# Ten of sixteen row-tile transposes of a mixer moved from TensorE to transposing DMAs

### What does this kernel compute?

```python
def rms_norm(x, g):
    x32 = x.astype(jnp.float32)
    y = x32 * lax.rsqrt(jnp.mean(x32 * x32, axis=-1, keepdims=True) + EPS)
    return y.astype(x.dtype) * g

def swiglu(h, w_gate, w_up, w_down):
    return (jax.nn.silu(h @ w_gate) * (h @ w_up)) @ w_down

def hybrid_mixer(h, w_in, b_in, sinks_a, rel_bias_b, g_grp_a, g_grp_b, w_out, b_out):
    proj = h @ w_in + b_in
    qa, ka, va, qb, kb, vb = jnp.split(proj, SPLITS, axis=-1)
    ...  # A: 8 heads, 2 chunks back, sinks, ALiBi; B: 8 heads, 8 chunks back, learned bias
    y = jnp.concatenate([rms_norm(oa, g_grp_a), rms_norm(ob, g_grp_b)], axis=-1)
    return y @ w_out + b_out

def sandwich(x, y_fn, g_pre, g_post, shift, scale, gate, weight):
    h = rms_norm(x, g_pre) * (1.0 + scale[:, None, :]) + shift[:, None, :]
    y = rms_norm(y_fn(h), g_post)
    return x + weight * gate[:, None, :] * y

x = sandwich(x, ffn1, g_pre_ffn1, g_post_ffn1, mod[:, 0], mod[:, 1], mod[:, 2], 0.5)
x = sandwich(x, mixer, g_pre_mix, g_post_mix, mod[:, 3], mod[:, 4], mod[:, 5], 1.0)
x = sandwich(x, ffn2, g_pre_ffn2, g_post_ffn2, mod[:, 6], mod[:, 7], mod[:, 8], 0.5)
```

### Which lines change?

Per mixer, seven of eight `turn` groups (tiles 0 to 6) and three of eight `back` groups (tiles 4 to 6) are replaced by transposing DMAs that SyncE issues in an order of its own from the plan (`oflip`, `bflip`). The group weight is multiplied into the rows of `WOUT` by eight VectorE instructions per mixer (`wog`), and `oht` becomes a copy for the one tile that is left. The next block's rows get two buffers of their own (`HB`), and the loads of `KAP` to `VBP` move into SyncE's plan. With other steps in it, the plan gives other orders on all engines.

```diff
+    HB = sb("HB", [128, 2, 1024], BF16)
...
-    XBUF = [XHB[:, 0, 0:1024], XHB[:, 1, 0:1024], YB[:], SG1B]
+    XBUF = [XHB[:, 0, 0:1024], XHB[:, 1, 0:1024], YB[:], SG1B, HB[:, 0, :], HB[:, 1, :]]
+    OFLIP = [(0, 1, 2, 3, 4, 5, 6), (0, 1, 2, 3, 4, 5, 6)]
+    HFLIP = [(4, 5, 6), (4, 5, 6)]
...
-        return hf == 1 and s < 2 and t < TPH - 1
+        return t in HFLIP[hf] if s == 2 else hf == 1 and s < 2 and t < TPH - 1
 
     def xbuf_of(s, t):
-        return t % 2 if s else 2 + t % 2
+        return (2, 0, 4)[s] + t % 2
...
-                step("dve", ("fin", m), 2.6, [("pv", first[m + 1] - 1), ("back", m - 2) if m >= 2 else None], 0)
+                step("dve", ("fin", m), 2.6, [("pv", first[m + 1] - 1)] + ([("oadd", m - 2)] if m >= 2 else []), 0)
                 step("dve", ("onsq", m), 1.5, [("fin", m)], 1)
                 step("pool", ("onroot", m), 1.1, [("onsq", m)], 0)
-                step("dve", ("scale", m), 1.05, [("onroot", m), ("turn", m - 1) if m else None], 0)
-                step("pe", ("turn", m), 0.46, [("scale", m)], 0, 1)
-                step("dve", ("oht", m), 1.25, [("turn", m)], 0, 0, ("turn", m))
+                by_pe = m not in OFLIP[hf]
+                free = None if not m else ("turn" if m - 1 not in OFLIP[hf] else "oflip", m - 1)
+                step("dve", ("scale", m), 1.05, [("onroot", m), free], 0)
+                if by_pe:
+                    step("pe", ("turn", m), 0.46, [("scale", m)], 0, 1)
+                    step("dve", ("oht", m), 1.1, [("turn", m)], 0, 0, ("turn", m))
+                else:
+                    step("sp", ("oflip", m), 4.5, [("scale", m)], 0)
                 for hh in range(2):
-                    step("pe", ("out", m, hh), 1.95, [("oht", m)], 0, 1)
+                    step("pe", ("out", m, hh), 1.95, [("oht" if by_pe else "oflip", m), ("wog", 7)], 0, 1)
                     step("act", ("osq", m, hh), 0.82, [("out", m, hh)], 0)
                     step("dve", ("ogate", m, hh), 0.72, [("osq", m, hh)], 0, 0, ("out", m, hh))
                 step("pool", ("oroot", m), 1.4, [("osq", m, 1)], 0)
                 step("dve", ("oadd", m), 1.3, [("ogate", m, 1), ("oroot", m)], 0)
                 step("act", ("fsq", m), 1.28, [("oadd", m)], 1)
                 step("pool", ("froot", m), 1.1, [("fsq", m)], 0)
-                step("dve", ("pre", m), 0.78, [("froot", m)], 0)
-                step("pe", ("back", m), 0.46, [("pre", m)], 0, 2)
-                step("act", ("mod_a", m), 1.85, [("back", m)], 0, 0, ("back", m, "a"))
-                step("dve", ("mod_d", m), 1.38, [("back", m)], 0, 0, ("back", m, "d"))
+                free = None if m < 2 else ("bflip" if m - 2 in HFLIP[hf] else "back", m - 2)
+                step("dve", ("pre", m), 0.78, [("froot", m), free], 0)
+                if m not in HFLIP[hf]:
+                    step("pe", ("back", m), 0.46, [("pre", m)], 0, 2)
+                    step("act", ("mod_a", m), 1.85, [("back", m)], 0, 0, ("back", m, "a"))
+                    step("dve", ("mod_d", m), 1.38, [("back", m)], 0, 0, ("back", m, "d"))
+                else:
+                    step("sp", ("bflip", m), 4.5, [("pre", m)], 0)
+                    step("act", ("mod_a", m), 1.85, [("bflip", m)], 0)
+                    step("dve", ("mod_d", m), 0.9, [("bflip", m)], 0)
+            for k in range(8):
+                step("dve", ("wog", k), 0.6, [("exp", 4)], 2)
+            if hf == 0:
+                step("sp", ("kv", 0), 0.6, [("evac", 4, 0, 1)], 3)
+                step("sp", ("kv", 1), 0.6, [("evac", 2, g, 1) for g in range(4)], 3)
+                step("sp", ("kv", 2), 0.6, [("evac", "va", 6, 7)], 3)
+                step("sp", ("kv", 3), 0.6, [("evac", "vb", 7)], 3)
...
         def out_proj(hf, m, hh, bank):
-            w.wait_ge(*at("wo%d" % hh, hf))
-            w.wait_ge(*at("oht", hf, m))
+            w.wait_ge(*at("wog", hf))
+            w.wait_ge(*at("oflip" if m in OFLIP[hf] else "oht", hf, m))
             claim(bank)
             for k in range(8):
                 e.matmul(PS[bank][:], lhsT=HT[:, k, m * 128:(m + 1) * 128], rhs=WOUT[:, hh, k, :], start=(k == 0), stop=False)
...
                 elif kind == "oht":
                     w.wait_ge(*at("oturned", hf, m))
-                    e.tensor_tensor(out=HT[:, :, m * 128:(m + 1) * 128],
-                                    in0=PSB[:, mix.bank["turn", m][0], :].rearrange("p (k t) -> p k t", t=128),
-                                    in1=COLB[:, 61:69].unsqueeze(2).broadcast_to([128, 8, 128]),
-                                    op=ALU.mult).then_inc(*done("oht", hf, m))
+                    e.tensor_copy(out=HT[:, :, m * 128:(m + 1) * 128],
+                                  in_=PSB[:, mix.bank["turn", m][0], :].rearrange("p (k t) -> p k t",
+                                                                                  t=128)).then_inc(*done("oht", hf, m))
+                elif kind == "wog":
+                    for hh in range(2):
+                        w.wait_ge(*at("wo%d" % hh, hf))
+                    ins = e.tensor_scalar(out=WOUT[:, :, m, :], in0=WOUT[:, :, m, :], scalar1=COLB[:, 61 + m:62 + m],
+                                          scalar2=None, op0=ALU.mult)
+                    if m == 7:
+                        ins.then_inc(*done("wog", hf))
...
                 elif kind == "pre":
-                    scale(hf, 2, m, X[:, m, :], m % 2)
+                    if m >= 2:
+                        w.wait_ge(*at(*turned(hf, 2, m - 2)))
+                    scale(hf, 2, m, X[:, m, :], xbuf_of(2, m))
                 elif kind == "mod_d":
-                    mod(hf, 2, m, mix.bank["back", m][0])
...
+        def mixer(hf):
+            for name in PLAN[hf].order["sp"]:
+                kind, m = name
+                if kind == "oflip":
+                    w.wait_ge(*at("oscaled", hf, m))
+                    e.dma_start_transpose(out=HT[:, :, m * 128:(m + 1) * 128], in_=YB[:]).then_inc(*landed("oflip", hf, m))
+                elif kind == "bflip":
+                    w.wait_ge(*at("scaled", hf, 2, m))
+                    e.dma_start_transpose(out=HT[:, :, m * 128:(m + 1) * 128],
+                                          in_=XBUF[xbuf_of(2, m)]).then_inc(*landed(*turned(hf, 2, m)))
+                elif m == 0:
+                    w.wait_ge(*at(*evac(0, 4, 0, 1)))
+                    e.dma_start(out=KAP[:], in_=KAT[:, 512:1024]).then_inc(*landed("kv0"))
+                elif m == 1:
+                    for j in range(4):
+                        w.wait_ge(*at(*evac(0, 2, j, 1)))
+                    w.wait_ge(*at("dot", 8, 1, 3))
+                    e.dma_start(out=KBP[:], in_=KBT[:, :, 512:1024]).then_inc(*landed("kv1"))
+                elif m == 2:
+                    w.wait_ge(*at("vones", 0))
+                    w.wait_ge(*at("va", 0, 7))
+                    e.dma_start(out=VAP[:], in_=VA[:, 4:8, :]).then_inc(*landed("kv2"))
+                elif m == 3:
+                    w.wait_ge(*at("vb", 0, 7))
+                    e.dma_start(out=VBP[:], in_=VB[:, 4:8, :]).then_inc(*landed("kv3"))
...
                 gg_store(2)
-                w.wait_ge(*at(*evac(0, 4, 0, 1)))
-                e.dma_start(out=KAP[:], in_=KAT[:, 512:1024]).then_inc(*landed("kv0"))
-                for j in range(4):
-                    w.wait_ge(*at(*evac(0, 2, j, 1)))
-                w.wait_ge(*at("dot", 8, 1, 3))
-                e.dma_start(out=KBP[:], in_=KBT[:, :, 512:1024]).then_inc(*landed("kv1"))
-                w.wait_ge(*at("vones", 0))
-                w.wait_ge(*at("va", 0, 7))
-                e.dma_start(out=VAP[:], in_=VA[:, 4:8, :]).then_inc(*landed("kv2"))
-                w.wait_ge(*at("vb", 0, 7))
-                e.dma_start(out=VBP[:], in_=VB[:, 4:8, :]).then_inc(*landed("kv3"))
+            mixer(hf)
```

More of the change, by code:

```diff
@@ L316, in __init__ @@
                 holder[i] = s
-            self.todo = {e: [] for e in ("pe", "act", "dve", "pool", "dma")}
+            self.todo = {e: [] for e in ("pe", "act", "dve", "pool", "dma", "sp")}
             self.info = {}
@@ L417, in run @@
             free_at = {e: 0.0 for e in self.todo}
-            hop = {"pe": 0.28, "act": 0.12, "dve": 0.12, "pool": 0.12, "dma": 1.5}
+            hop = {"pe": 0.28, "act": 0.12, "dve": 0.12, "pool": 0.12, "dma": 1.5, "sp": 0.12}
             pool = {b: 0.0 for b in range(5)}
@@ L478, in run @@
                         kind = "fill" if name in self.fills else name[0]
-                        if engine in ("pe", "pool", "dma") and kind in seen and kind in ("score", "pv", "fill", "part", "load", "wd", "landed", "turn", "out", "back"):
+                        if engine in ("pe", "pool", "dma", "sp") and kind in seen and kind in ("score", "pv", "fill", "part", "load", "wd", "landed", "turn", "out", "back", "oflip", "bflip", "wog"):
                             continue
@@ L868, in mixer @@
                 elif kind == "back":
```

(17 more changed lines are left out.)

### What does the profiler show before the change?

The page is one execution under the profiler, slowest core; times in us unless marked ns, Lnnn a source line. Parts: engine busy times, 40 slices in busy tenths (PEclk is TensorE's granted clock), DMA queues, the critical chain, the costliest instruction groups (busy, mean ns, idle before and its releaser), DMA issues.

```text
span 1288.3 us, 19937 instructions; the slowest of 8 cores (1280.1 to 1288.3 us)
## 1 busy us (share of the span) xinstructions
PE 1218.2 (95%) x7219; PEld 580.9 (45%) x7219; DVE 567.1 (44%) x1042; ACT 427.8 (33%) x767; POOL 207.3 (16%) x393
## 2 busy tenths in 40 slices
PE   2699999999999999999999999999998999999997
PEld 1344344444455444444444444444455444444443
DVE  3135633893577765221442121234257866612122
ACT  3242113243467443111432111134276754311111
POOL 3010101331022111011320000011112211201000
PEclk9999999999999999999999999999999999999999
DMA  9996997957444469588688665411733146968411
GB/s 175 172 205 108 164 179 135 151 92 133 68 83 81 84 114 167 107 155 206 170 190 168 111 125 104 82 33 41 132 50 67 35 74 112 164 113 152 90 49 66
DMA packets 46872, 151.68 MB, mean 118 GB/s; under 512 B 18186, under 2 KB 23351, under 8 KB 35128
## 3 DMA queue, kind: packets, MB, share of 16 engines
q0 software_dynamic: 25984, 129.51, 56.6%
q1 hardware_dynamic: 20792, 20.90, 5.9%
HBM read 257.06 MB, written 8.40 MB: 206 GB/s over the span
## 4 chain that ended last, share of the span: by engine, by line
PE 86%; DMA 6%; DVE 3%; issue 2%; ACT 2%; POOL 1%; DVEq 0%; ACTq 0%; POOLq 0%
PE psall L629 21%; PE psall L605 17%; PE psall L610 17%; PE psall L740 11%; PE psall L698 7%; PE psall L759 4%; DMA RING<-w_gu 3%; PE psall L712 2%; DMA R<-w_adat 2%; PE psall L821 2%; PE psall L794 1%; DMA RING<-w_adat 1%; PE psall L575 1%; DVE R L1143 1%; PE psall L760 1%
## 5 line engine op out<-in xcount | busy, mean ns | idle before, releaser
L629 PE MATMUL psall<-R 128*128 128x512 bf16 x1408 | 305.5, 379 | 0.0
L1156 DVE TENSOR_TENSOR R<-SG,psall 128x512 bf16<-128x512 f32 x136 | 93.3, 687 | 329.2 <-PE psall L610 322.7
L605 PE MATMUL psall<-HT,RING 128*128 128x512 bf16 x928 | 220.9, 381 | 5.5 <-DMA RING<-w_gu 5.5
L610 PE MATMUL psall<-HT,RING 128*128 128x512 bf16 x928 | 219.7, 380 | 0.0
L629 PEld LDWEIGHTS psall<-R 128*128 128x128 bf16 x1408 | 137.6, 98 | 164.7
L926 ACT ACTIVATE SG<-psall 128x512 f32<-128x512 f32 x136 | 81.2, 597 | 362.2 <-PE psall L605 342.3
L740 PE MATMUL psall<-HT,RING 128*128 128x512 bf16 x640 | 146.8, 379 | 0.6 <-DVE R L1294 0.5
L605 PEld LDWEIGHTS psall<-HT,RING 128*128 128x128 bf16 x928 | 91.0, 98 | 115.6 <-issue 7.3
L610 PEld LDWEIGHTS psall<-HT,RING 128*128 128x128 bf16 x928 | 91.0, 98 | 110.1 <-issue 1.1
L1011 ACT ACTIVATE R<-psall 128x1024 bf16<-128x1024 f32 x89 | 88.8, 1024 | 32.1 <-PE psall L794 18.7
L1173 DVE TENSOR_TENSOR XH<-psall,GG 128x1024 f32<-128x1024 f32 x32 | 39.1, 1222 | 132.5 <-ACT SG L937 132.5
(11 more groups left out here) (146 smaller groups left out, 1094.1 us busy)
## 6 DMA issues: line engine op xcount, KB each, us to landing
RING<-w_gu POOLq DMA_DIRECT2D x53, 1024.0 KB, 9.1
R<-w_down POOLq DMA_DIRECT2D x44, 512.0 KB, 17.3
RING<-w_in POOLq DMA_DIRECT2D x10, 1024.0 KB, 9.8
RING<-w_adat POOLq DMA_DIRECT2D x8, 1024.0 KB, 10.7
out<-X SPq DMA_DIRECT2D x16, 512.0 KB, 2.7
R<-w_adat POOLq DMA_DIRECT2D x6, 1024.0 KB, 16.8
R<-w_gu POOLq DMA_DIRECT2D x5, 1024.0 KB, 71.7
X<-x POOLq DMA_DIRECT2D x8, 512.0 KB, 36.5
```

Of the source, the lines that this page charges most:

```text
L605: ins = e.matmul(PS[bG][:], lhsT=rb[:, k, jj * 128:(jj + 1) * 128], rhs=HT[:, k, tb * 512:(tb + 1) * 512], start=(k == 0), stop=(k == 7))
L610: ins = e.matmul(PS[bU][:], lhsT=rb[:, k, 256 + jj * 128:256 + (jj + 1) * 128], rhs=HT[:, k, tb * 512:(tb + 1) * 512], start=(k == 0), sto ...
L629: ins = e.matmul(PS[b0 + hh][:], lhsT=AT[:, t // 4, j, (t % 4) * 128:(t % 4 + 1) * 128], rhs=WD[:, j, hh * 512:(hh + 1) * 512], start=(j = ...
L1156: e.tensor_tensor(out=AT[:, tb, g % 11 * 2 + jj, :], in0=SG[:, i % 2, :], in1=PS[(i % 3) * 2 + 1][:], op=ALU.mult).then_inc(*done("mul", h ...
```

### How long did it take before?

| what | value |
|---|---|
| time, median of 3 runs | 1290.41 us (1290.31 to 1316.43) |
| the profiled execution's span, slowest core | 1288.3 us (cores 1280.1 to 1288.3) |
| TensorE busy | 1218.2 us, 95% of the span |
| VectorE, ScalarE, GpSimd busy | 44%, 33%, 16% |
| chain that ended last | TensorE 86%, DMA 6%, VectorE 3% |
| queue q1 (SyncE's DMAs) | 20792 packets, 20.90 MB, 5.9% of 16 engines |

### What happened to the run time?

New time over old: 1.0191, so slower.

The kernel became slower: it takes 1.0191 of the time of before, with a 95% interval of 1.016 to 1.0223. On the 1290.36 us median of before that is 24.6 us more, about 1315 us. The median over all four runs, 1326.64 us (1312.26 to 1341.08), contains two slow ones, with a lower clock on some cores, which this ratio and the later ones leave out. The profiled execution took 1312.26 us, with a span of 1310.7 us on the slowest core, core 6.

The account below looks back on a forecast made before the run. The prediction took TensorE to bound the kernel in the mixers: 1290.4 us, minus 9.0 for twenty transpose groups taken from it, plus 3 for late DMAs, gives about 1284 us, between 1275 and 1295 us.

Parts of the forecast that it names:

- TensorE bounds the mixers, so work taken from it shortens the end almost one for one (9.0 us).: In three long mixer stretches TensorE is nearly always busy; twenty transpose groups leaving it save 9.0 us.
- The 0.45 us for one group of transposes: On TensorE in the mixers, from the start of eight transposes to the next matmul; 20 x 0.45 = 9.0 us.
- Late DMAs cost some 3 us in all, most land near 4 us.: Transposing DMAs before fourteen output projections: the order allows 4.5 us each; late ones stop TensorE, some 3 us charged.
- VectorE was not the limit; nothing is counted for the scaling of the output weights.: In the mixers VectorE loses fourteen multiplies and gets sixteen small scalings of output weights; counted as nothing.
- The strongest slower way: all fourteen DMAs land in 7.0 us, 1316 us.: Before output projections, TensorE waits 14 x 2.5 = 35 us against 9 saved; chance of over 2% slower 0.04.
- The tail stays as it was.: The last tile of each mixer keeps its TensorE transposes, so the tail was to stay unchanged.

### Why was the prediction wrong?

It forecast 1284 us, slightly faster, in a range of 1275 to 1295 us; the kernel takes about 1315 us, 1.0191 of before (1.016 to 1.0223). The main cause is one collision: in the second mixer a transposing DMA for attention rows is issued between two 1 MB weight loads and lands 14.5 to 27.8 us after its issue, and TensorE, whose order is fixed, stands for 7.4 to 20.7 us on every core and comes back at its lower clock (on core 6 the next eight matmuls take 3.21 instead of 1.89 us). With only these two loads moved behind the DMA the kernel is at 1.0079 (1.0042 to 1.0116) of before, so the collision is some 1.1% or 14 us; the second mixer's stretch fell by as much, from 326.7 to 312.5 us. The second cause is the scaling of the output weights with the orders that come with it: in the kernel with none of the twenty DMAs, moving the group weight back behind the transposes took off 0.66%, or 8.5 us. And the gain that was to outweigh such costs did not come.

- *TensorE bounds the mixers, so work taken from it shortens the end almost one for one (9.0 us).* This step failed first. The 0.45 us for one group of transposes was right, but no gain arrived that can be told from noise: with all twenty DMAs and no collision the kernel is at 1.0079, with none of the twenty and the rest of the change at 1.0059 (1.0038 to 1.0079). The profiles show where the 9.0 us went. From the second of these kernels to the first, the matmuls whose result is not used, with which the plan fills gaps, rise from 54 to 73, some 4 us. TensorE's idle time rises from 19.0 to 25.7 us in the two mixers' stretches (each from the last matmul of one down projection to the first of the next), of which 3.1 to 8.2 us by core are waits for the new DMAs. The busy time on which the step rested also held such filler, 28 of the 32 unused matmuls of the kernel before. Without its 32 (7.0 us) that kernel is at 0.9975 (0.9942 to 1.0009); its two stretches shrink by 1.0 us together, about half of the time coming back as idle time, and some lost to a lower clock in the second mixer (0.99 against 1.00). That the attention steps of the other engines set the pace at these places fits this, but is not shown by a run of its own.
- *Late DMAs cost some 3 us in all, most land near 4 us.* The median was well guessed: 4.6 us. The term was mis-sized: output projections wait 11.4 to 23.2 us per core in all for these DMAs, and still 3.1 to 8.2 us with the collision taken out. The cost lies in the slowest one, and the step judged by medians and by the DMA engines' mean share of 0.24 to 0.40 over 40 to 55 us. The same DMA took 2.8 to 3.4 us on the eight cores with no load beside it, 7.2 to 9.0 us with one and 14.5 to 27.8 us with two, so the dependence on the loads is shown. How they delay it is shown in part. Its 1056 small packets take turns with 256 of 8 KB. The Trainium skill (DMA: Bandwidth & Descriptors, "Queues, rings and completion order") gives the rule, a whole packet of one queue before the next; 65 and 70 packets in a stretch of 4 us agree with it. But the second of the two loads was slow as well, 11.9 to 30.0 us against 7.9 to 9.1 us when it was issued after the DMA, and what slowed both stays open.
- *VectorE was not the limit; nothing is counted for the scaling of the output weights.* This step failed as well. The eight scalings per mixer run as one piece of 3.25 us early in the first mixer, in front of the first tile's normalising, which starts 2.9 us later; the first output projection comes 5 us later. The change without any of its DMAs costs 0.59%; with the group weight moved back behind the transposes as well it is at 0.9993 (0.998 to 1.0007). That is 0.0066 x 1290 = 8.5 us for the scalings, the wait of all output projections for them and the plan's other orders together; the share of each is open. VectorE's 44% of the span said little of the first mixer, where the profile before has it busy for 43.7 of 55 us.
- *The strongest slower way: all fourteen DMAs land in 7.0 us, 1316 us.* The time is near by luck; the mechanism is another. Not all were late by 2.5 us; one was late by 10 us and more, and the saving of 9 us that this sum still subtracted did not exist.
- *The tail stays as it was.* No run contradicts this.

What stays open, beside what is said above: the share of the DMAs for the next block's rows. Alone with the scalings they are at 1.0063 (1.0039 to 1.0086), indistinguishable from 1.0059 without them, though their late landings stop ScalarE and VectorE by up to 7.5 and 6.0 us. And every set of DMAs gives the plan other orders, so the shares are those of these orders. They do not add up stretch by stretch either: the scalings alone lengthen the first mixer's stretch by 5 us, but in the whole change it is only 1.7 us longer than before, so the DMAs may have brought a little there (one profiled execution each).

### What carries over to other kernels?

A busy share counts filler as work: before pricing work taken from an engine, take the filler away in the kernel as it is, and see whether the time moves and whether the clock does. A small DMA that an in-order engine waits for must be priced beside the bulk loads that may be in flight at that moment, not by its median; keep loads out of its way by a wait, which took back 1.1 of the 1.9% here, or give the consumer more slack. Moving a multiplication from each tile's rows to the weights takes it out of every tile's chain, but may put it, in one piece, at the head of the chain where everyone waits for it.

### What was not expected of the hardware?

One transposing DMA of a 128 x 1024 bf16 tile took from 2.7 to 27.8 us from issue to landing, in the same kernel, by what else was in flight (2.8 to 3.4 us for one and the same DMA with no load beside it, 14.5 to 27.8 us with two). The second of these loads slowed down with it, to 11.9 to 30.0 us from the 7.9 to 9.1 us that it took when issued after the DMA. After a stand of 12 us TensorE's clock was at its lower level: the next eight matmuls took 3.21 instead of 1.89 us, and the granted clock of core 6 was 0.80 from 1000 to 1020 us and 0.91 from 1020 to 1040 us. With its 32 unused matmuls left out, the kernel before kept a mean clock of 0.992 to 0.994 against 0.995 to 0.998, and its time did not become measurably longer.
